# Three constant matmuls behind each of three strips of the conditioning, and the second pass's weight pairs as two transfers of 2 MB

### Which function is being tuned?

```python
sc = silu(c)
mod = sc @ w_ada[l] + b_ada[l]                 # 1024 x 6144
shift_a, scale_a, gate_a, shift_f, scale_f, gate_f = split(mod, 6)
h = rmsnorm(x, g_attn[l]) * (1 + scale_a) + shift_a
proj = h @ w_in[l] + b_in[l]                   # 1024 x 2304
o = concat(moba_attention(...), swa_attention(...))
x = x + gate_a * (o @ w_out[l] + b_out[l])     # 1024 x 1024
h = rmsnorm(x, g_ffn[l]) * (1 + scale_f) + shift_f
combine = softmax_over_top4(h @ w_router + b_router)
for e in range(32):                            # 12 MB of weights each
    gu = h @ w_gate_up[e] + b_gate_up[e]       # 1024 x 2048
    g = minimum(gu[:, :1024], 7); u = clip(gu[:, 1024:], -7, 7)
    y = ((u + 1) * (g * sigmoid(1.702 * g))) @ w_down[e] + b_down[e]
    out = out + combine[:, e:e + 1] * y
x = rmsnorm(x + gate_f * out, g_final)
```

### What was edited?

Two things are changed. First, `keep_clock(n)` now issues n matmuls and not 4n; the calls that were there keep their number (4, 4 and 8), and a new call issues three matmuls behind each of the strips 1, 2 and 3, ahead of the `mod_total` that waits for the strip's copy. Second, the second pass of experts (24 chunks) is taken out of the loop of the queue's program: each pair of chunks comes as two transfers of 2 MB, each begun when its own slot is free, where it was one of 4 MB begun when both were. The second chunk of a pair counts on the slot's other semaphore, so TensorE's program, which keeps its loop, waits at the first chunk of a pair for both semaphores.

```diff
--- before.py
+++ after.py
@@ -239,10 +239,18 @@
             here = sum(1 for m in range(PRE, n + 1) if m % RING == n % RING and (m - PRE) // CPE in SINGLE_LAST)
             return past - sum(1 for m in range(PRE, n + 1) if m % RING == n % RING) + first_pass + here
 
+        def early_of_pair(odd):
+
+            return (sum(1 for m in range(PRE) if m % RING == odd % RING) +
+                    sum(1 for m in HALVED if m % RING == odd % RING) +
+                    sum(1 for m in range(PRE, odd + 1) if m % RING == odd % RING))
+
         def wait_weights(eng, n, it, opening, closing):
 
             if first_of_group(n):
                 wait_half(eng, n, 0, it)
+                if not (opening or closing):
+                    eng.wait_ge(half_in[(n + 1) % RING][1], 16 * early_of_pair(n + 1))
             elif opening and (n - PRE) // CPE in SINGLE_FIRST or closing and (n - PRE) // CPE in SINGLE_LAST:
                 eng.wait_ge(half_in[n % RING][0], 16 * slot_loads(n, closing))
 
@@ -391,7 +399,14 @@
                                          ).then_inc(half_in[n % RING][0], 16)
 
             load_experts(0, 0, opening=True)
-            all_rounds(sp, load_experts, begin=1)
+            for n in range(PRE, PRE + EPB * CPE):
+                at = (n - PRE) % GROUP
+                group = bass.ds(EPB * CPE // GROUP + (n - PRE) // GROUP, 1)
+                sp.wait_ge(half_used, 2 * EPB * CPE + 2 * (n + 1 - RING))
+                sp.dma_start(ring[:, n % RING].rearrange("p k n -> p (k n)"),
+                             w_experts[group, :, at].rearrange("a p n -> p (a n)")
+                             ).then_inc(half_in[(n + 1) % RING][1] if at == 0 else half_in[(n - 1) % RING][0], 16)
+            all_rounds(sp, load_experts, begin=2)
             for n, (t, c) in enumerate(((0, 0), (0, 1), (1, 1), (1, 0))):
                 sp.wait_ge(*((fin_ready, n + 1) if n < 3 else (fin_act, 1)))
                 sp.dma_start(out[t * P:(t + 1) * P, c * CW:(c + 1) * CW], out_rows[:, t, c * CW:(c + 1) * CW]
@@ -978,7 +993,7 @@
 
             def keep_clock(n, spare):
 
-                for j in range(4 * n):
+                for j in range(n):
                     pe.matmul(spare[:, j % 4 * P:(j % 4 + 1) * P], earlier[:, :], ident[:, :], start=True, stop=True)
 
             def mod_strips(i):
@@ -1014,10 +1029,10 @@
 
             pe.wait_ge(sc_ready, 1)
             pe.wait_ge(consts, 5)
-            keep_clock(1, bank[6])
+            keep_clock(4, bank[6])
             mod_strips(0)
             pe.wait_ge(line_copied, 1)
-            keep_clock(1, bank[7])
+            keep_clock(4, bank[7])
             for t in range(TT):
                 pe.wait_ge(xn_ready, t + 1)
                 for half in range(2):
@@ -1074,8 +1089,9 @@
             for i in range(1, 4):
                 mod_total(i - 1)
                 mod_strips(i)
+                keep_clock(3, bank[7])
             mod_total(3)
-            keep_clock(2, bank[7])
+            keep_clock(8, bank[7])
             n = chunk_no(Q_M)
             for kind in HEAD_CHUNKS[n:chunk_no(KV_S)]:
                 slot = ring[:, n % RING]
@@ -1398,7 +1414,8 @@
                         to = (U, Y)[c][:, 0:QW]
                         for k in range(KT):
                             if ending and k == HT:
-                                pe.wait_ge(half_in[n % RING][1], 16 * ((PRE - 1 - n % RING) // RING + 2))
+                                pe.wait_ge(half_in[n % RING][1], 16 * ((PRE - 1 - n % RING) // RING + 2) +
+                                           (0 if first_of_group(n) else 16 * EPB * CPE // RING))
                             if k == 0:
                                 wait_weights(pe, n, it, opening, closing)
                             if k == HT and opening and n in HALVED:
```

### What does the profiler show before the change?

One profiled execution on the slowest core, in us unless ns is written; L12 is line 12 of the kernel. 1 busy time (PEld: TensorE's weight loads), 2 busy tenths in 40 slices (PEclk: granted clock), 3 DMA queues, 4 the chain that ended last, 5 costly groups with the idle time before them and its releaser, 6 DMA issues.

```text
span 1092.9 us, 19157 instructions
## 1 busy us (share of the span) xinstructions
PE 1024.5 (94%) x8204; PEld 679.0 (62%) x8204; DVE 333.7 (31%) x938; ACT 118.6 (11%) x281; POOL 6.2 (1%) x15
## 2 busy tenths in 40 slices
PE   6999999999999999998989898985999999999997
PEld 3768546666666666665656565653666665656564
DVE  1485834313132322131313131320313131313133
ACT  2113632000100000001000000000000000000002
POOL 0000001000000000000000000000000000000000
PEclk9899999999999999999999999997999999999999
DMA  9999949999999999999999999999999999999995
GB/s 375 400 423 388 391 163 410 410 428 416 436 426 436 427 434 429 434 429 434 429 434 429 434 429 434 430 433 425 421 431 426 437 428 435 428 425 426 427 427 215
DMA packets 30062, 450.59 MB, mean 412 GB/s; under 512 B 4488, under 2 KB 7228, under 8 KB 9276
## 3 DMA queue, kind: packets, MB, share of 16 engines
q1 hardware_dynamic: 28900, 447.56, 96.6%
q10 hardware_dynamic: 1112, 2.31, 0.6%
HBM read 448.39 MB, written 1.47 MB: 412 GB/s over the span
## 4 chain that ended last, share of the span: by engine, by line
PE 57%; DMA 39%; issue 2%; DVE 1%; SPq 0%; ACT 0%; DVEq 0%
DMA ring<-w_experts 37%; PE bank L1330 24%; PE bank L1413 13%; PE bank L1043 4%; PE bank L1286 3%; PE bank L1163 2%; PE bank L1277 2%; DMA ring<-w_head 2%; PE bank L1298 1%; PE bank L1092 1%; PE bank L1326 1%; PE bank L1106 0%; PE bank L1386 0%; PE bank L1117 0%; PE bank L1132 0%
## 5 line engine op out<-in xcount | busy, mean ns | idle before, releaser
L1330 PE MATMUL bank<-ring,late 128*64 128x256 f32 x4096 | 479.2, 382 | 31.8 <-DMA ring<-w_experts 17.4
L1330 PEld LDWEIGHTS bank<-ring,late 128*64 128x64 f32 x4096 | 286.6, 137 | 179.5 <-issue 29.8
L1413 PE MATMUL bank<-ring,late 128*64 128x256 f32 x2048 | 240.4, 386 | 15.5 <-DMA ring<-w_experts 15.5
L1413 PEld LDWEIGHTS bank<-ring,late 128*64 128x64 f32 x2048 | 143.5, 138 | 100.0 <-issue 26.2
L882 DVE TENSOR_TENSOR late<-bank,gates 64x256 f32<-64x256 f32 x128 | 54.0, 422 | 172.5 <-PE bank L1413 171.7
L902 DVE TENSOR_SCALAR late<-bank 128x256 f32<-128x256 f32 x64 | 27.1, 424 | 225.2 <-PE bank L1330 225.2
L895 DVE TENSOR_SCALAR late<-bank 128x512 f32<-128x512 f32 x32 | 22.1, 691 | 214.3 <-PE bank L1330 214.3
L572 ACT ACTIVATE late<-late 128x512 f32<-128x512 f32 x32 | 20.1, 630 | 503.6 <-DVE late L895 503.6
L1277 PEld LDWEIGHTS bank<-late,x_rows 128*128 128x128 f32 x544 | 62.0, 192 | 7.0 <-issue 6.2
L1277 PE MATMUL bank<-late,x_rows 128*128 128x128 f32 x544 | 65.2, 278 | 0.0
L1286 PE MATMUL bank<-late 128*128 128x256 f32 x256 | 59.4, 385 | 0.0
(11 more groups left out here) (179 smaller groups left out, 432.5 us busy)
## 6 DMA issues: line engine op xcount, KB each, us to landing
ring<-w_experts SPq DMA_DIRECT2D x72, 4096.0 KB, 29.1
ring<-w_experts SPq DMA_DIRECT2D x42, 2048.0 KB, 29.6
ring<-w_head SPq DMA_DIRECT2D x36, 1024.0 KB, 18.0
ring<-w_experts SPq DMA_DIRECT2D x12, 1024.0 KB, 8.7
late<-bias_lines SPq DMA_DIRECT2D x2, 1024.0 KB, 21.7
x_rows<-x SPq DMA_DIRECT2D x2, 512.0 KB, 4.7
gates<-b_ada_row SPq DMA_DIRECT2D x2, 512.0 KB, 18.5
ring<-w_kv SPq DMA_DIRECT2D x2, 512.0 KB, 18.5
```

Of the source, the lines that this page charges most:

```text
L1330: last = pe.matmul(to[half * SLOTS:(half + 1) * SLOTS, c * QW:(c + 1) * QW], xT_e[:, e // 2 % 2, k, odd * SLOTS:(odd + 1) * SLOTS], ring[: ...
L1413: last = pe.matmul(to[rows * SLOTS:(rows + 1) * SLOTS, :], actT[:, blk * P + part * SLOTS:blk * P + (part + 1) * SLOTS], ring[:, n % RING, ...
```

### How fast was the old version?

| | before |
|---|---|
| time, median of three | 1097.6 us (1092.48 to 1097.85) |
| profiled execution: its time, its span | 1094.62 us, 1092.9 us |
| TensorE matmul busy | 1024.5 us (94%) |
| VectorE, ScalarE busy | 333.7 us (31%), 118.6 us (11%) |
| moved by the transfers | 450.59 MB, mean 412 GB/s |
| chain that ended last | PE 57%, DMA 39%, of it `ring<-w_experts` 37% |
| mean granted TensorE clock | 0.984 |

### What was predicted before the run?

The prediction took transfers to set the time from the experts to the end. It counted 3.3 us for TensorE's lead and 0.7 for the second pass, 4.0 in sum: 1093.6 us, between 1088 and 1098.

### Faster or slower?

Run time stayed within half a per cent, down by 0.4%.

| | before | after |
|---|---|---|
| time, median of 11 | 1094.81 us (1091.3 to 1097.91) | 1090.32 us (1089.59 to 1092.39) |
| span of the profiled execution | 1092.9 us | 1088.4 us |
| TensorE matmul busy | 1024.5 us | 1025.4 us |
| mean granted TensorE clock | 0.984 | 0.987 |

The ratio of the times is 0.996 (95% interval 0.9946 to 0.9974): the change makes the kernel 0.4% faster, clear of the noise and under half a per cent. With eight more executions the median of before is 2.8 us lower than the 1097.6 us of its first three.

A forecast was written before the change was run, and what follows sets the result against it.

The forecast's parts named there:

- TensorE's lead in the head is worth the same at the end: Each microsecond TensorE gains before the head's last chunks closes a microsecond of the transfers' gap at 140 to 160 us.
- The size of the lead: At 30 to 38 us, kept clock saves 0.9 (strip's sums), 1.8 (constants), 1.1 (projection): 3.8 us at most, 3.3 counted.
- The transfers of the second pass: Second pass of experts: 20 us at 413 GB/s would be 0.4 us shorter at 422; 0.7 us counted for the pass.
- Where TensorE catches up with the transfers: TensorE was to catch up with the transfers early in the second pass and then wait; no size given.
- The slower case: Clock still falls at 30 to 38 us; nine added matmuls cost 1.4 us, smaller transfers lose as much: about 1100.5 us.
- the kernel before always loses these microseconds: TensorE loses time at about 30 to 38 us, its clock at the half level; 3.8 us at most to regain.

### Why was the prediction right, and what it did not see?

The main cause of the gain is the clock of TensorE at 28 to 38 us. Without constant matmuls behind the strips of the conditioning it fell to its half level there (0.50 of the full clock) in three of four profiled executions, for about 7 to 10 us; with them it stayed full in all three that were profiled. The lead that TensorE so gains in the head ends a gap of the transfers earlier, and all of the lead arrives at the end. The traces show it by a mark, VectorE's first read of the finished attention output, right behind the head's last projection chunk: it came at 158.87 us and now comes at 155.39, 3.5 us earlier, and the span ended 4.5 us earlier (1092.9 to 1088.4 us). Between 120 and 170 us, around the gap, the transfers moved 259 GB/s and now move 287: 1.4 MB more, which at 426 GB/s is 3.3 us of transfers. With the constants alone the kernel took 1091.16 us beside 1093.22 of the kernel before (ratio 0.9981, 0.9967 to 0.9994); with the transfers alone 1093.03 (0.9994, 0.9979 to 1.001).

- **That TensorE's lead in the head is worth the same at the end: right.** The prediction said that the transfers set the end and stand still only between about 140 and 160 us, until TensorE reaches the last chunks of the head. (The gap begins a little earlier: the share is 0.33 already from 135 to 140 us.) With 16 more constant matmuls ahead of the projection, at full clock, the mark came 2.9 us later and the end 3.0 us later. Over all seven traces the mark lies between 154.5 and 159.0 us and the span ends between 1087.7 and 1092.9 us, and from mark to end it is always 933.0 to 934.0 us.
- **The size of the lead: close.** Counted were 3.3 us, 3.8 at most; the second projection began 3.48 us earlier (51.77 to 48.29 us). The sums of the strip went from 1.87 to 0.97 us and the constants ahead of the projection from 3.62 to 1.89, as counted. The projection gained 0.8 us and not 1.1. The strip itself gained 0.9 us (2.02 to 1.14), which was not counted, and the strip's weights landed 0.6 us later in that execution. Counted from that landing the lead is 4.1 us, above the 3.8 that were named as the most. The three matmuls behind the last strip took 0.86 us beside a copy of 0.70, so they lay under it but for 0.1 us.
- **The transfers of the second pass: not borne out.** Counted were 0.7 us, carried over to the pass from 20 us in which pairs of 4 MB moved 413 GB/s. The step that failed is to take these 20 us for the pass. Between 254 and 306 us the three traces with pairs of 4 MB moved 423, 426 and 421 GB/s, and the four with two transfers of 2 MB 428, 427, 427 and 427. But between 306 and 371 us it was 433, 428 and 432 with 4 MB, and 428, 428, 427 and 427 with 2 MB, and from 240 to 400 us, which takes in the whole pass, 429, 427 and 428 beside 428, 428, 429 and 428: what the smaller transfers gained was given back. From mark to end the means are 933.6 us with 4 MB and 933.2 with 2 MB, 0.4 us less, but two executions of the kernel before differ by 0.9 there (934.0 and 933.1). So the 1.0 us that the first pair of traces shows behind the mark is not shown to be more than scatter.
- **Where TensorE catches up with the transfers: wrong, without harm to the sum.** It was said to be early in the second pass. In the trace of before TensorE first waited for expert weights at 387 us, when the last chunk of the second pass was done. The transfers were busy all the same (share 1.00 from 240 to 400 us).
- **The slower case.** If the clock still fell, the nine added matmuls were to cost 1.4 us. That is the price of the three behind the last strip (six records of 0.23 us, from 3.62 us for 16); all nine would take 4.1. Its 1100.5 us also lay above the range that was given. In the traces the case did not arise.
- **That the kernel before always loses these microseconds: wrong.** The prediction took the fall of the clock from one trace and set it down as a fixed cost. It differs between executions: the same program without the constants behind the strips took 1089.48 us with the full clock (projection at 32.60 us) and 1094.39 us with the half level (projection at 36.32 us), and its twelve timed executions, on one chip, lie in two groups, 1089.5 to 1090.6 and 1092.9 to 1094.9 us. So the change does not make the fastest execution faster by 3.5 us; it takes away the long ones: all 23 timed executions of the changed kernel and of the constants alone stayed at or under 1092.63 us, and 25 of the 40 of the kernel before took longer. The kernel before reached from 1089.6 to 1097.9 us, the changed one from 1089.6 to 1092.4. How much faster the median is depends on how often the clock fell in the executions that it is compared with: 4.5 us for the changed kernel in one comparison, 2.1 us for the constants alone in the other.
- **The time itself.** Forecast were 1093.6 us, 4.0 less than the 1097.6 us known of before; measured were 1090.32, 4.5 less than the 1094.81 us of the longer series. The difference was met better than the time, because the three times of before that were known happened to be high. That it was met so closely is in part luck: it hangs on how often the clock fell, the 0.7 us for the transfers did not show, and of the 0.9 us that the strip gained uncounted 0.6 went to a later landing.

Three things stay open. What decides in an execution whether the clock falls is not shown. The same program was seen with and without the fall, but on two chips, so the chip may have a part in it; for chance from one execution to the next speak the two groups of times on one chip, and that on the other chip the fall came at about 28 us in one trace and at about 30 in another, with the same program in the head. Nor is it shown that the fall makes the two groups, as none of the slower seven was traced. The mean granted clock of a whole execution does not tell them apart (0.987 to 0.991 in the faster five, 0.982 to 0.989 in the other seven), as it mixes the head with falls far behind it: from 740 to 860 us the clock was 0.94 in the trace of before and 0.98 in that of the changed kernel, and from mark to end these two differ by 1.0 us. Last, five of the first eleven executions of the kernel before took 1097.3 to 1097.9 us, 2.7 us or more above any that was profiled, so what they lost besides is not known.

The Trainium skill, "TensorE: Matmul & The Clock Gate", section "What's actually happening", says that the clock has two levels, set by how busy TensorE has been recently, and that the look at it runs freely and does not start with the kernel. The traces agree as far as they go: apart from the windows in which it changes, the windows of 2 us between 20 and 40 us show 0.50 or 1.00, and without the constants behind the strips the fall came at about 28 us in two executions, at about 30 in a third and not at all in a fourth.

### What carries over to other kernels?

Where an engine off the main limit decides when the buffers of a saturated queue come free, look for the one place where the queue stands still, and follow the engine back from there: here every microsecond won or lost on that path was one at the end. Constant matmuls in the short waits of a thinly used stretch can keep TensorE's clock up (full in three of three traces here, in one of four without them), and cost little if they lie under a copy or a landing. A clock that falls in some executions only can show as a wide spread or as two groups of times, so look at several executions before taking one trace's loss as the cost. And read a rate over the whole stretch that a change touches: a part of it can show a gain that the rest gives back.

### What did the runs show of the hardware?

The same program, without constant matmuls behind the strips, kept TensorE's full clock in one execution and fell to the half level (0.50, the lower of 1.2 and 2.4 GHz) at 28 us in another, on another chip, though in both TensorE waited for strips that landed at the pace of the transfers. The span of the execution with the fall was 4.9 us longer.

While the queue was never empty (share 1.00 to 1.01 from 240 to 400 us), the size of the transfers made no difference that shows in the rate: with the second pass's weight pairs in transfers of 4 MB it was 427 to 429 GB/s over that stretch, and with the pairs as two transfers of 2 MB 428 to 429.
